# A mixture-of-experts kernel: the row of the sum buffer goes by the parity of the expert's place, one scatter per expert and block

## The chip, the cores and the metric

The kernel runs on one core of one Trainium2 chip. The metric is the device time of one execution in microseconds (us); lower is better.

## The reference

Two layers of a diffusion backbone over 1024 tokens of width 1024 (and 256 context tokens in the first layer's attention), all in float32. Each layer has a token mixer (attention in layer 0, a Fourier mixer in layer 1), and after it a mixture of 64 experts, of which each token takes 8. Cut to the part that the change touches:

```python
def moe_ffn(tok, ...):                       # 1024 tokens x 1024
    wts, top_e = ...                         # 8 experts of 64 for each token, with weights
    for each block of rows of one expert e:  # tokens that chose e, gathered
        xb = tok[rows]
        hb = silu(xb @ w_gate[e]) * (xb @ w_up[e])     # 1024 -> 256
        y = y.at[rows].add((hb @ w_down[e]) * wb[:, None])   # 256 -> 1024, added at the tokens' rows
    return y + shared_expert(tok)
```

So a token's row of `y` is added to eight times, by eight different experts. Two additions to one row of memory must not be under way at once.

## The kernel before

The experts' stage of a layer works through a fixed list of blocks of 128 rows. Each of the 64 experts has a share of rows that is set beforehand (`UNITS`, in units of 32 rows) and a place in a fixed order (`ORDER`). `schedule` packs the shares in that order into T = 71 full blocks in each layer; a block holds rows of one expert or of two, of 28 blocks in each layer those of two. Rows of a share that no token fills are padding: their weight is zero, and their index points at a row beyond the tokens (`DUMMY + p`), which the gather leaves out by its bounds check and which the scatter before the change writes like any other. What an expert has beyond its share goes into overflow blocks at the end, in a hardware loop that runs at least once.

For each block b, these run as a pipeline over five engines:

- VectorE (DVE) builds a one-hot matrix (`onehot`, L1565), from which TensorE (PE) computes the block's token indices and weights (`index`, L1797); DVE turns them into index columns (`indices`, L1580 to L1588).
- GpSimd (POOL) gathers the 128 token rows by an indirect DMA (`gather`, L1530); DVE and ScalarE (ACT) transpose them (L1601, L1758).
- PE multiplies by gate and up (`gate_up`, L1828); ACT and DVE form the hidden rows (L1770, L1606) and DVE transposes them (`spread`, L1616); PE multiplies by down (`down`, L1854).
- DVE writes the target rows (`targets`, L1649) and the weighted result (`weigh`, L1642) into one of two buffers `yo`.
- POOL scatters the 128 rows with an add into the buffer `y_dram` in memory (`add`, L1542). `y_dram` has two rows for each token, and a later stage adds the two. In a block of two experts, the rows of the second go to the odd row, everything else to the even row.

The waits around the scatter: a scatter waits until the one before it has landed (`added`, L1539); `targets` and `weigh` of block b wait until the scatter of block b - 2 has landed, since they write its buffers (L1641, L1647). All of DVE's work is one queue in program order: in the turn of block b it issues `onehot(b + 4)`, the transposition of block b + 2, `hidden(b)`, `spread(b)`, `indices(b + 4)`, `targets(b - 1)` and `weigh(b - 1)`. PE's queue is `gate_up(b)`, `index(b + 4)`, `down(b - 1)`. POOL's is `gather(b + 4)`, then `add(b - 1)`. SyncE (SP) loads the experts' weights, three transfers of 1 MB each, into a ring of four slots (`load_in`, `load_down`), and waits for PE to free a slot.

After the last scatter of a layer, SP loads the sums (`load_sums`, L265), and the rows of the last overflow block are added on PE for the first tiles and scattered for the others (`add_last`, L283).

Of the kernel before, what the change touches and what calls it, by code (L numbers as in the profile page):

```python
# [143 lines left out]
def constants():  # L144
# [27 lines left out]
    wrow = np.where(p[:, None] == 0, first + P, first + FGW - p[:, None])  # L172
    small = np.zeros((P, 16), f)
    small[:, 0] = DUMMY + p
# [4 lines left out]
    for l in range(DEPTH):  # L179
        turns, _, last = schedule(l)  # L180
        small[:, 5 + l] = len(turns) + 1 + p
        small[0, 5 + l] = last[EXPERTS - RING] + 2
    for j in range(1, P // UNIT):
        small[:, 8 + j] = p >= j * UNIT
    return {
# [17 lines left out]
def trunk(nc, A, out):  # L203
# [9 lines left out]
    with ExitStack() as whole:  # L213
# [34 lines left out]
        gather_sems = [[sem(f"gathered_l{l}_{i}") for i in range(2)] for l in range(DEPTH)]  # L248
        scatter_sems = [sem(f"added_l{l}") for l in range(DEPTH)]
        early_sum_in, early_ln_in = sem("early_sum_in"), sem("early_ln_in")  # L250
# [1158 lines left out]
        def experts(layer, place, moving, ids, skey, ring, slots, small, w_in, wd_in, load_in, load_down, expert, spent,  # L1409
                    hot, pad, idx, xg, yo, own_sems, yo_out, early_sums, early_norm):  # L1410
            gathered, added = gather_sems[layer], scatter_sems[layer]
            E = EXPERTS
# [4 lines left out]
            with ExitStack() as ctx:  # L1417
# [3 lines left out]
                w_all = sb("w_all", [P, TABLE])  # L1421
                idx_out = sb("idx_out", [P, 2], U32)
                xT = sb("xT", [P, 2, KT, P])
# [38 lines left out]
                def columns_ready(eng, b):  # L1462
# [15 lines left out]
                with nc.Block(no_gpsimd_drain=True) as block:  # L1478
                    @block.sync
                    def _(sp):  # L1480
# [32 lines left out]
                        sp.wait_ge(added, (n + T - 1) * 16)  # L1513
                        sp.sem_inc(all_added, 1)
# [5 lines left out]
                    @block.gpsimd  # L1520
                    def _(pool):
                        pool.iota(ks[:], [[P, 8]], base=0, channel_multiplier=0,
                                  allow_small_or_imprecise_dtypes=True).then_inc(ks_done, 1)

                        def gather(b, par, lag):
                            pool.wait_ge(idx_done, b + 1)
                            rows_read(pool, b - lag)
                            if not isinstance(b, int):
                                settle(pool, waited)
                            pool.indirect_dma_start(out=xg[:, par], out_offset=None, in_=u_dram,  # L1530
                                                    in_offset=bass.IndirectOffsetOnAxis(ap=idx[:, par:par + 1], axis=0),
                                                    bounds_check=SEQ - 1, oob_is_err=False
                                                    ).then_inc(gathered[par], 16)
# [12 lines left out]
                        for par in range(2):  # L1546
                            pool.wait_ge(yo_out[par], 16 * (NT // 2))
                        gather(AHEAD, AHEAD % 2, 2)
                        for b in range(1, T):
                            if b + AHEAD <= T:  # L1550
                                gather(b + AHEAD, (b + AHEAD) % 2, 2)
                            add(b - 1, (b - 1) % 2)
                        pool.wait_ge(table_in, 16)
                        n = blocks(pool)
                        with pool.Fori(0, n) as i:
                            add(T - 1 + i, 1 - GP)
                            gather(T + 1 + i, GP, 1)

                    @block.vector
                    def _(dve):  # L1560
# [68 lines left out]
                        def weigh_over(b, i):  # L1629
                            dve.wait_ge(left_mm, i + 1)  # L1630
                            dve.wait_ge(added, b * 16)
                            for c in range(2):
# [12 lines left out]
                        def targets(b, par, before):  # L1645

                            at_least(dve, added, before)  # L1647
                            j = 8 + (turns[b][1][3] // UNIT if isinstance(b, int) and len(turns[b]) > 1 else 0)
                            dve.scalar_tensor_tensor(out=idx_out[:, par:par + 1], in0=idx_all[:, ds(b, 1)], scalar=2.0, in1=small[:, j:j + 1],  # L1649
                                                     op0=ALU.mult, op1=ALU.add).then_inc(out_idx, 1)  # L1650

                        def picks(b, i):

                            link = Links(dve, picks_own, i * 4)
                            dve.wait_ge(added, (T - 1) * 16)
                            tiles = EARLY[layer]
# [59 lines left out]
                        for b in range(1, T):  # L1716
# [14 lines left out]
                            if b + AHEAD <= T:  # L1731
                                indices(b + AHEAD, par, 2)
                            targets(b - 1, 1 - par, max(0, b - 2) * 16)
                            weigh(b - 1, 1 - par, max(0, b - 2) * 16)
                        targets(T - 1, 1 - GP, (T - 2) * 16)
                        weigh(T - 1, 1 - GP, (T - 2) * 16)
                        with dve.Fori(0, blocks(dve)) as i:
# [4 lines left out]
                            picks(T + i, i)  # L1742
                            targets(T + i, 1 - GP, (T + i) * 16)
                            weigh_over(T + i, i)
# [591 lines left out]
        def moe(layer, src, w, logits, early_sums, early_norm=None):  # L2336
            with ExitStack() as ctx:
# [5 lines left out]
                slots = sb("slots", [P, 9 * P])  # L2343
                small = sb("e_small", [P, 16])
                hot = mod[:, 2 * D:3 * D].bitcast(BF16).rearrange("p (a t c) -> p a t c", a=2, t=NT)
# [72 lines left out]
```

## Time and profile before

| | |
|---|---|
| median of 3 runs | 2788.69 us (2787.66 to 2790.99) |
| the profiled execution | 2790.57 us |
| its span, first to last instruction | 2788.7 us |
| mean granted TensorE clock | 0.979 |
| PE busy | 2642.1 us (95% of the span) |
| DVE busy | 2028.7 us (73%) |
| ACT busy | 1365.7 us (49%) |
| POOL busy | 503.8 us (18%) |
| moved by DMA | 705.71 MB, 253 GB/s in the mean |
| scatters of blocks (L1542) | 142, 71 in each layer |

Times in the profile are of one execution. The experts' stage of layer 0 runs from about 745 to 1560 us, that of layer 1 from about 1910 to 2739 us. A busy PE in the table isn't PE at its peak, and idle time of an engine that isn't the bottleneck costs nothing.

### The profile page before, as it was taken

How to read it: one execution, taken by the hardware profiler on the slowest of the kernel's cores; microseconds unless marked ns; L12 is line 12 of the kernel's file. 1: busy time of each engine (PE TensorE's matmuls, PEld its weight loads, DVE VectorE, ACT ScalarE, POOL GpSimd, SP SyncE). 2: the span in 40 equal slices, each digit the busy share in tenths (PEclk: the TensorE clock that was granted, in tenths of full speed). 3: DMA queues.
4: the chain of work that ended last, by engine and by line, in shares of the span. 5: the costliest groups of instructions: out<-in, count | busy, mean ns of one | idle time of the engine just before them, and what ended most of it. 6: DMA issues, size and time to landing. Idle time of an engine off the chain costs nothing. (4 is left out here: it accounts for less than half of the span.)

```text
span 2788.7 us, 41585 instructions
## 1 busy us (share of the span) xinstructions
PE 2642.1 (95%) x13706; PEld 1192.6 (43%) x13707; DVE 2028.7 (73%) x5299; ACT 1365.7 (49%) x3174; POOL 503.8 (18%) x404
## 2 busy tenths in 40 slices
PE   7998999999899999999999799998999999999995
PEld 3444666455433433334333374453433334333332
DVE  4996666585588888888787646755887878778865
ACT  1113666343265666666665242423655666666641
POOL 0000000110022222222222211101222222222222
PEclk9999999999999999999999899999999999999998
DMA  9777400201599999999999722017999999998996
GB/s 380 252 267 204 159 17 9 82 31 52 212 348 349 335 314 360 350 368 351 371 319 310 223 99 89 31 53 306 333 303 342 309 377 354 337 370 287 337 327 206
DMA packets 147105, 705.71 MB, mean 253 GB/s; under 512 B 18987, under 2 KB 24363, under 8 KB 94665
## 3 DMA queue, kind: packets, MB, share of 16 engines
q1 hardware_dynamic: 104252, 556.14, 51.1%
q0 software_dynamic: 42336, 144.81, 20.8%
q8 instruction: 110, 1.80, 0.3%
q10 hardware_dynamic: 304, 2.11, 0.2%
q14 instruction: 103, 0.84, 0.1%
HBM read 597.50 MB, written 114.84 MB: 255 GB/s over the span
## 5 line engine op out<-in xcount | busy, mean ns | idle before, releaser
L1758 ACT ACTIVATE xT<-xt_blocks 32x256 f32<-32x256 f32 x2208 | 913.5, 414 | 120.5 <-DVE xt_blocks L1601 93.9
L1828 PE MATMUL exG<-ring,xT 128*32 128x512 f32 (+2 forms) x2352 | 682.8, 596 | 7.8 <-DMA ring<-in_exp_w_up_dram 5.2
L1616 DVE STREAM_TRANSPOSE ex_hT<-ex_h 32x64 f32<-32x64 f32 x2304 | 543.5, 236 | 34.6
L1828 PEld LDWEIGHTS exG<-ring,xT 128*32 128x32 f32 (+2 forms) x2352 | 240.5, 141 | 350.4 <-issue 344.3
L1542 POOL DMA_INDIRECT y_scratch<-wide_w,idx_out x142 | 229.8, 1618 | 826.0 <-DVE idx_out L1649 441.2
L1854 PE MATMUL exD<-ring,ex_hT 128*32 128x512 f32 (+2 forms) x1176 | 358.5, 616 | 5.9 <-DVE wide_w L1642 5.8
L1828 PE MATMUL exG<-wide_w,xT 128*32 128x512 f32 (+2 forms) x1072 | 319.2, 595 | 1.4 <-issue 1.4
L1828 PE MATMUL exG<-wide_t,xT 128*32 128x512 f32 (+2 forms) x1024 | 315.6, 599 | 3.0 <-DVE xT L1595 2.5
L1770 ACT ACTIVATE ex_e<-exG 128x256 f32<-128x256 f32 x142 | 54.5, 384 | 467.8 <-PE exG L1828 463.6
L1530 POOL DMA_INDIRECT wide_t<-u_scratch,idx x144 | 152.1, 1056 | 434.6 <-DVEq L1590 350.0
L1601 DVE STREAM_TRANSPOSE xt_blocks<-wide_t 128x1024 f32<-128x1024 f32 x138 | 171.3, 1241 | 52.5 <-DMA wide_t<-u_scratch,idx 49.9
L1642 DVE SCALAR_TENSOR_TENSOR wide_w<-exD,w_all,mod 128x1024 f32<-128x1024 f32 x142 | 182.3, 1284 | 5.6 <-PE exD L1854 5.0
L1565 DVE TENSOR_TENSOR mod<-place,slots 128x1024 bf16<-128x1024 f32 (+3 forms) x196 | 174.2, 913 | 5.7 <-PEq L234 4.7
L1606 DVE TENSOR_TENSOR ex_h<-ex_e,exG 128x256 f32<-128x256 f32 x142 | 85.0, 599 | 126.8 <-ACT ex_e L1770 121.2
L1854 PEld LDWEIGHTS exD<-ring,ex_hT 128*32 128x32 f32 (+2 forms) x1176 | 116.6, 143 | 135.8 <-issue 134.8
L1828 PEld LDWEIGHTS exG<-wide_w,xT 128*32 128x32 f32 (+2 forms) x1072 | 106.5, 135 | 153.8 <-issue 153.0
L793 DVE TENSOR_REDUCE mx<-pair 128x1 f32<-128x640 f32 (+1 forms) x128 | 100.6, 787 | 94.4 <-PE pair L921 94.4
L1854 PE MATMUL exD<-wide_w,ex_hT 128*32 128x512 f32 (+2 forms) x536 | 164.2, 597 | 0.1
L1854 PE MATMUL exD<-wide_t,ex_hT 128*32 128x512 f32 (+2 forms) x512 | 162.3, 601 | 0.0
L1828 PEld LDWEIGHTS exG<-wide_t,xT 128*32 128x32 f32 (+2 forms) x1024 | 104.7, 137 | 124.4 <-issue 122.3
L1239 ACT ACTIVATE u2T<-mod 32x256 f32<-32x256 f32 x224 | 92.7, 414 | 107.1 <-DVE mod L1113 104.5
L313 POOL TENSOR_TENSOR rstd<-var,halves 128x1 f32<-128x1 f32 x42 | 63.0, 1500 | 439.7 <-DVE var L299 439.7
(362 smaller groups left out, 3273.3 us busy)
## 6 DMA issues: line engine op xcount, KB each, us to landing
ring<-in_exp_w_gate_dram SPq DMA_DIRECT2D x64, 1024.0 KB
ring<-in_exp_w_up_dram SPq DMA_DIRECT2D x64, 1024.0 KB
ring<-in_exp_w_down_dram SPq DMA_DIRECT2D x64, 1024.0 KB
wide_t<-in_exp_w_gate_dram SPq DMA_DIRECT2D x34, 1024.0 KB
wide_t<-in_exp_w_up_dram SPq DMA_DIRECT2D x34, 1024.0 KB
wide_t<-in_exp_w_down_dram SPq DMA_DIRECT2D x34, 1024.0 KB
wide_w<-in_exp_w_gate_dram SPq DMA_DIRECT2D x32, 1024.0 KB
wide_w<-in_exp_w_up_dram SPq DMA_DIRECT2D x32, 1024.0 KB
```

The costliest lines, as they stand in the source:

```text
L793: dve.tensor_reduce(mx[:, p % 2, j:j + 1], halves_of(p, pair[p % 2])[j], AX, ALU.max).then_inc(own, 1)
L1239: last = act.activation(uT[m * UNIT:(m + 1) * UNIT, t % DEEP, :, a * UNIT:(a + 1) * UNIT], parts[a * UNIT:(a + 1) * UNIT, m], ACT.Copy)
L1530: pool.indirect_dma_start(out=xg[:, par], out_offset=None, in_=u_dram, in_offset=bass.IndirectOffsetOnAxis(ap=idx[:, par:par + 1], axis=0) ...
L1542: pool.indirect_dma_start(out=y_dram[layer], out_offset=bass.IndirectOffsetOnAxis(ap=idx_out[:, par:par + 1], axis=0), in_=yo[:, par], in_ ...
L1565: last = dve.tensor_tensor(hot[:, par, :, at:at + n], place[:, :, r:r + 1].to_broadcast([P, NT, n]), slots[:, start:start + n].unsqueeze(1 ...
L1601: dve.transpose(xt[:], xg[:, par]).then_inc(blocks_done, 1)
L1606: dve.tensor_tensor(hid[:, par].rearrange("t (k p) -> t p k", k=FK), e[:].rearrange("t (p k) -> t p k", k=FK), psG[par][:, 1].rearrange("t ...
L1616: last = dve.transpose(hT[m * UNIT:(m + 1) * UNIT, par].rearrange("p (k t) -> p k t", k=FK)[:, :, a * UNIT:(a + 1) * UNIT], hid[a * UNIT:( ...
L1642: dve.scalar_tensor_tensor(out=yo[:, par], in0=psD[:].rearrange("p a b -> p (a b)"), scalar=w_all[:, ds(b, 1)], in1=gate2, op0=ALU.mult, o ...
L1758: last = act.activation(xT[m * UNIT:(m + 1) * UNIT, par, :, a * UNIT:(a + 1) * UNIT], parts[a * UNIT:(a + 1) * UNIT, m], ACT.Copy)
L1828: last = pe.matmul(psG[par][p:p + m], xT[:, par, k, p:p + m], ring[s % RING][:, 0:2, k * FF:(k + 1) * FF], start=k == 0, stop=k == KT - 1)
L1854: last = pe.matmul(psD[p:p + m, c], hT[:, b % 2, k * P + p:k * P + p + m], ring[s % RING][:, 2, k * D + c * 512:k * D + (c + 1) * 512], st ...
```

## The change

The row of the sum buffer no longer goes by the place of the expert within the block, but by the parity of its place s in the order: all rows of expert s go to row `2 * token + s % 2`. Each block of the first 69 is scattered by one indirect DMA for each of its experts: one or two, 96 in all in place of 69. The second of two covers the partitions from 0, and the indices of the first expert's rows are put beyond the bounds. A bounds check, which is new, leaves out all rows at or beyond `2 * SEQ`: these and the padding. A scatter waits only at the first block of its expert, and then for all scatters of experts of the same parity with a lower place, the nearest of them two places ahead; scatters of one expert don't wait for each other. There is one semaphore for each parity of block and parity of expert. The last two blocks and the overflow blocks are scattered whole, as before, each behind everything before it (`add_late`, `late_added`). `targets` writes one index column for each expert of the block, with constants in `small` for each case.

```diff
@@ constants
+        for b in range(2):
+            for s, _, _, start, _ in turns[b - 2]:
+                small[start:, 16 + 2 * l + b] = s % 2
-    for j in range(1, P // UNIT):
-        small[:, 8 + j] = p >= j * UNIT
+    for half in range(2):
+        for j in range(P // UNIT):
+            small[:, 8 + 4 * half + j] = half + 2 * YROWS * (p < j * UNIT)
@@ experts
+                def scatters(par, half, before_turn=T - 2, before_expert=E):
+
+                    return sum(1 for b in range(par, before_turn, 2) for s, *_ in turns[b] if s % 2 == half and s < before_expert)
+
+                def weighted_rows_free(eng, b):
+
+                    for half in range(2):
+                        at_least(eng, added[b % 2][half], 16 * scatters(b % 2, half, before_turn=b))
+
+                def all_scattered(eng):
+
+                    for par in range(2):
+                        for half in range(2):
+                            eng.wait_ge(added[par][half], 16 * scatters(par, half))
@@ add, on POOL
                             pool.wait_ge(y_done, b + 1)
                             pool.wait_ge(out_idx, b + 1)
-                            at_least(pool, added, b * 16)
+                            for j, (s, _, _, at, n) in enumerate(turns[b]):
+                                if first[s] == b:
+                                    for q in range(2):
+                                        at_least(pool, added[q][s % 2], 16 * scatters(q, s % 2, before_expert=s))
+                                pool.indirect_dma_start(out=y_dram[layer],
+                                                        out_offset=bass.IndirectOffsetOnAxis(ap=idx_out[0:at + n, par, j:j + 1], axis=0),
+                                                        in_=yo[0:at + n, par], in_offset=None, bounds_check=2 * SEQ - 1, oob_is_err=False,
+                                                        compute_op=ALU.add).then_inc(added[par][s % 2], 16)
+
+                        def add_late(b, par, landed):
+
+                            pool.wait_ge(y_done, b + 1)
+                            pool.wait_ge(out_idx, b + 1)
+                            at_least(pool, late_added, landed)
                             if not isinstance(b, int):
                                 settle(pool, waited)
-                            pool.indirect_dma_start(out=y_dram[layer], out_offset=bass.IndirectOffsetOnAxis(ap=idx_out[:, par:par + 1], axis=0),
-                                                    in_=yo[:, par], in_offset=None, compute_op=ALU.add).then_inc(added, 16)
+                            pool.indirect_dma_start(out=y_dram[layer], out_offset=bass.IndirectOffsetOnAxis(ap=idx_out[:, par, 0:1], axis=0),
+                                                    in_=yo[:, par], in_offset=None, bounds_check=2 * SEQ - 1, oob_is_err=False,
+                                                    compute_op=ALU.add).then_inc(late_added, 16)
@@ POOL's queue
-                            add(b - 1, (b - 1) % 2)
+                            if b < T - 1:
+                                add(b - 1, (b - 1) % 2)
+                        all_scattered(pool)
+                        add_late(T - 2, GP, 0)
@@ targets, weigh, on DVE
-                        def weigh(b, par, before):
+                        def weigh(b, par):
                             dve.wait_ge(d_mm, b + 2)
-                            at_least(dve, added, before)
+                            weighted_rows_free(dve, b)
-                            at_least(dve, added, before)
-                            j = 8 + (turns[b][1][3] // UNIT if isinstance(b, int) and len(turns[b]) > 1 else 0)
-                            dve.scalar_tensor_tensor(out=idx_out[:, par:par + 1], in0=idx_all[:, ds(b, 1)], scalar=2.0, in1=small[:, j:j + 1],
-                                                     op0=ALU.mult, op1=ALU.add).then_inc(out_idx, 1)
+                            weighted_rows_free(dve, b)
+                            for j, (s, _, _, at, _) in enumerate(turns[b][0:1 if b >= T - 2 else 2]):
+                                c = 8 + 4 * (s % 2) + at // UNIT if b < T - 2 else 16 + 2 * layer + b - (T - 2)
+                                last = dve.scalar_tensor_tensor(out=idx_out[:, par, j:j + 1], in0=idx_all[:, b:b + 1], scalar=2.0, in1=small[:, c:c + 1],
+                                                                op0=ALU.mult, op1=ALU.add)
+                            last.then_inc(out_idx, 1)
```

In the overflow loop, and in SP's and DVE's waits for the end of the stage, counts of `added` are replaced by counts of `late_added` in the same places.

## Rows read from the trace of the kernel before

**Rows 1.** The page: busy time of two engines, and the chain's shares by line.

```profile
PE 2642.1 (95%) x13706; PEld 1192.6 (43%) x13707; DVE 2028.7 (73%) x5299; ACT 1365.7 (49%) x3174; POOL 503.8 (18%) x404
...
DMA y_scratch<-wide_w,idx_out 11%; PE exG L1828 10%; PE exD L1854 5%; DMA ring<-in_exp_w_up_dram 0%; DVE ex_hT L1616 0%; DMA wide_w<-y_scratch 0%; PE exI L1797 0%; DMA y_scratch<-wide_w,last_idx 0%; DVE mod L1565 0%; DMA wide_t<-y_scratch 0%; DVE fx L1963 0%; PE sumY L276 0%; POOL z_rstd L1940 0%; DVE ex_h L1606 0%; POOL z_ss L1938 0%
```

**Rows 2.** Windows: length, busy time by engine, clock, DMA share, GB/s.

```profile
core 0: us, PE busy (x) PEld busy (x) DVE busy (x) ACT busy (x) POOL busy (x), PEclk, DMA share, GB/s
880.00:1100.00 220.00, 220.00 (x1328) 85.43 (x1320) 182.93 (x552) 140.53 (x342) 53.63 (x41) 1.00 0.98 338
...
2420.00:2520.00 100.00, 97.44 (x609) 37.63 (x608) 79.65 (x241) 61.98 (x151) 22.35 (x18) 1.00 1.02 367
```

**Rows 3.** PE's waits in 1130 to 1510 us and 2330 to 2530: total, times, longest.

```profile
PE exI L1797 <- DVE mod L1565: 8.1, 11, 2.1
...
PE exI L1797 <- DVE mod L1565: 5.5, 7, 1.3
```

**Rows 4.** The chain of waits in layer 1: start, length, what.

```profile
2387.83 11.10 DMA y_scratch<-wide_w,idx_out
...
2411.21 6.73 DMA y_scratch<-wide_w,idx_out
```

**Rows 5.** Timeline around the scatter of 2387.83 us: start, length, instruction, idle before it.

```profile
2387.06 0.16 DVE L1649 SCALAR_TENSOR_TENSOR idx_out<-idx_all,e_small 128x1 uint32<-128x1 f32 x1 [2.90 <-DMA y_scratch<-wide_w,idx_out]
...
2387.83 1.59 POOL L1542 DMA_INDIRECT y_scratch<-wide_w,idx_out  x1 [8.30 <-DVE idx_out L1649]
...
2389.69 0.36 PE L1797 MATMUL exI<-moving,mod 128*32 128x6 bf16 x32 [1.30 <-DVE mod L1565]
2389.72 1.03 POOL L1530 DMA_INDIRECT wide_t<-u_scratch,idx  x1 [0.30 <-issue]
```

**Rows 6.** Timeline of DVE, `hidden` (one instruction for each block).

```profile
884.64 0.61 DVE L1606 TENSOR_TENSOR ex_h<-ex_e,exG 128x256 f32<-128x256 f32 x1 [1.48 <-ACT ex_e L1770]
...
1208.32 0.60 DVE L1606 TENSOR_TENSOR ex_h<-ex_e,exG 128x256 f32<-128x256 f32 x1 [1.17 <-ACT ex_e L1770]
...
1520.20 0.60 DVE L1606 TENSOR_TENSOR ex_h<-ex_e,exG 128x256 f32<-128x256 f32 x1 [1.85 <-ACT ex_e L1770]
...
2367.33 0.61 DVE L1606 TENSOR_TENSOR ex_h<-ex_e,exG 128x256 f32<-128x256 f32 x1
...
2535.83 0.60 DVE L1606 TENSOR_TENSOR ex_h<-ex_e,exG 128x256 f32<-128x256 f32 x1 [0.16 <-ACT ex_e L1770]
```

**Rows 7.** DMA of 1130 to 1510 us (first two), then of 1100 to 1130.

```profile
DMA packets 23557, 134.19 MB, mean 353 GB/s; under 512 B 3074, under 2 KB 3074, under 8 KB 11314
...
q0 software_dynamic: 9792, 33.76, 34.7%
...
DMA packets 1987, 11.52 MB, mean 384 GB/s; under 512 B 278, under 2 KB 278, under 8 KB 887
```

**Rows 8.** One group of 1130 to 1510 us: count, busy, mean ns, idle before.

```profile
L1542 POOL DMA_INDIRECT y_scratch<-wide_w,idx_out x34 | 54.2, 1596 | 274.8 <-DVE idx_out L1649 220.0 <-DMA y_scratch<-wide_w,idx_out 28.8 <-DVE wide_w L1642 9.6
```

**Rows 9.** Timeline of DVE and POOL at the end of layer 1.

```profile
2706.50 0.16 DVE L1649 SCALAR_TENSOR_TENSOR idx_out<-idx_all,e_small 128x1 uint32<-128x1 f32 x1 [3.79 <-DMA y_scratch<-wide_w,idx_out]
...
2714.02 1.28 DVE L1642 SCALAR_TENSOR_TENSOR wide_w<-exD,w_all,mod 128x1024 f32<-128x1024 f32 x1
2714.55 1.55 POOL L1542 DMA_INDIRECT y_scratch<-wide_w,idx_out  x1 [5.71 <-DVE idx_out L1649]
```

**Rows 10.** The chain of waits at the end of layer 1.

```profile
2721.46 6.61 DMA y_scratch<-wide_w,idx_out
...
2728.83 6.48 DMA y_scratch<-wide_w,idx_out
...
2736.33 10.34 DMA wide_w<-y_scratch
...
2747.47 6.84 DMA y_scratch<-wide_w,last_idx
```

**Rows 11.** PE's waits in 2000 to 2320 us, those for weights.

```profile
PE exG L1828 <- DMA ring<-in_exp_w_up_dram: 5.2, 1, 5.2
```

More of the change, by code:

```diff
@@ L172, in constants @@
     wrow = np.where(p[:, None] == 0, first + P, first + FGW - p[:, None])
-    small = np.zeros((P, 16), f)
+    small = np.zeros((P, 20), f)
     small[:, 0] = DUMMY + p
@@ L248, in trunk @@
         gather_sems = [[sem(f"gathered_l{l}_{i}") for i in range(2)] for l in range(DEPTH)]
-        scatter_sems = [sem(f"added_l{l}") for l in range(DEPTH)]
+        scatter_sems = [[[sem(f"added_l{l}_{par}{half}") for half in range(2)] for par in range(2)] for l in range(DEPTH)]
+        late_sems = [sem(f"late_added_l{l}") for l in range(DEPTH)]
         early_sum_in, early_ln_in = sem("early_sum_in"), sem("early_ln_in")
@@ L1410, in experts @@
                     hot, pad, idx, xg, yo, own_sems, yo_out, early_sums, early_norm):
-            gathered, added = gather_sems[layer], scatter_sems[layer]
+            gathered, added, late_added = gather_sems[layer], scatter_sems[layer], late_sems[layer]
             E = EXPERTS
@@ L1421, in experts @@
                 w_all = sb("w_all", [P, TABLE])
-                idx_out = sb("idx_out", [P, 2], U32)
+                idx_out = sb("idx_out", [P, 2, 2], U32)
                 xT = sb("xT", [P, 2, KT, P])
@@ L1512, in _ @@
                                 sp.dma_start(early_norm[:, j], A[name][layer, 1:2].to_broadcast([P, D])).then_inc(norm_in, 16)
-                        sp.wait_ge(added, (n + T - 1) * 16)
+                        sp.wait_ge(late_added, (n + 1) * 16)
                         sp.sem_inc(all_added, 1)
@@ L1555, in _ @@
                         with pool.Fori(0, n) as i:
-                            add(T - 1 + i, 1 - GP)
+                            add_late(T - 1 + i, 1 - GP, (i + 1) * 16)
                             gather(T + 1 + i, GP, 1)
@@ L1630, in weigh_over @@
                             dve.wait_ge(left_mm, i + 1)
-                            dve.wait_ge(added, b * 16)
+                            dve.wait_ge(late_added, (i + 2) * 16)
                             for c in range(2):
@@ L1637, in weigh_over, with targets, targets_over @@
                             last.then_inc(y_done, 1)
-                        def weigh(b, par, before):
+                        def weigh(b, par):
                             dve.wait_ge(d_mm, b + 2)
-                            at_least(dve, added, before)
+                            weighted_rows_free(dve, b)
                             dve.scalar_tensor_tensor(out=yo[:, par], in0=psD[:].rearrange("p a b -> p (a b)"), scalar=w_all[:, ds(b, 1)], in1=gate2,
                                                      op0=ALU.mult, op1=ALU.mult).then_inc(y_done, 1)
-                        def targets(b, par, before):
-                            at_least(dve, added, before)
-                            j = 8 + (turns[b][1][3] // UNIT if isinstance(b, int) and len(turns[b]) > 1 else 0)
-                            dve.scalar_tensor_tensor(out=idx_out[:, par:par + 1], in0=idx_all[:, ds(b, 1)], scalar=2.0, in1=small[:, j:j + 1],
+                        def targets(b, par):
+                            weighted_rows_free(dve, b)
[4 more added lines that the diff above has]
+                            last.then_inc(out_idx, 1)
+                        def targets_over(b, i):
+                            dve.wait_ge(late_added, (i + 2) * 16)
+                            dve.scalar_tensor_tensor(out=idx_out[:, 1 - GP, 0:1], in0=idx_all[:, ds(b, 1)], scalar=2.0, in1=small[:, 8:9],
                                                      op0=ALU.mult, op1=ALU.add).then_inc(out_idx, 1)
@@ L1654, in picks @@
                             link = Links(dve, picks_own, i * 4)
-                            dve.wait_ge(added, (T - 1) * 16)
+                            dve.wait_ge(late_added, 16)
                             tiles = EARLY[layer]
@@ L1732, in _ @@
                                 indices(b + AHEAD, par, 2)
[L1733 to L1736, printed above, removed]
+                            targets(b - 1, 1 - par)
+                            weigh(b - 1, 1 - par)
+                        targets(T - 1, 1 - GP)
+                        weigh(T - 1, 1 - GP)
                         with dve.Fori(0, blocks(dve)) as i:
@@ L1742, in _ @@
                             picks(T + i, i)
-                            targets(T + i, 1 - GP, (T + i) * 16)
+                            targets_over(T + i, i)
                             weigh_over(T + i, i)
@@ L2343, in moe @@
                 slots = sb("slots", [P, 9 * P])
-                small = sb("e_small", [P, 16])
+                small = sb("e_small", [P, 20])
                 hot = mod[:, 2 * D:3 * D].bitcast(BF16).rearrange("p (a t c) -> p a t c", a=2, t=NT)
```

## The prediction

> **What bounds the kernel now.** I began with the page. PE is busy for 95% of the span, so PE looks like the bound; but the chain that ended last runs for 11% of the span, about 300 us, through the scatters of blocks and not through PE [rows 1]. A chain through a transfer that lies beside a busy PE says that two things take almost the same time. So the second view was the windows: in 880 to 1100 us PE is never idle, in 2420 to 2520 us it is idle for 2.6 of 100 us, and in both the DMA engines are busy all the time, with 338 and 367 GB/s [rows 2]. The third was PE's waits in such later stretches: all for `onehot` on DVE, 8.1 us in layer 0 and 5.5 us in layer 1 [rows 3]. DVE isn't full there (80 of 100 us [rows 2]), so something holds it up, and the timeline shows what: at 2387.06 us DVE has stood for 2.90 us at `targets` until a scatter landed; the next scatter goes out 0.77 us later, and PE waits 1.30 us for the `onehot` that stands behind `targets` and `weigh` in DVE's queue [rows 5]. The chain gives the price of one link: 11.10 us from issue to landing, and 6.73 us for one at 2411.21 [rows 4].
>
> The rate is read from `hidden`, which runs once for each block. From 884.64 to 1208.32 us there are 30 blocks, 10.79 us each; from 1208.32 to 1520.20 there are 28, 11.14 us each; in layer 1 from 2367.33 to 2535.83 there are 15, 11.23 us each [rows 6]. I take 10.79 us as PE's own period: PE has no gap in that stretch [rows 2]. A link of the scatters' chain, 11.10 us and 0.77 us to the next, is longer. The two buffers hide the difference for the first half of a stage, then it comes out at PE.
>
> **The change part by part.**
>
> *The wait.* A scatter waits for experts two places ahead in place of the block before. By the schedule 30 waits in layer 0 and 33 in layer 1 still end at the block directly before, out of 69 blocks; such blocks come at most three in a row. For them a link stays at 11.87 us (11.10 and 0.77), a loss of 1.1 us against PE's period each, 3.3 us after three; between them the scatters run ahead again, and the buffers, which are free two periods (21.6 us) after, cover it. What the chain costs today is then removed: in layer 0 between 8.1 us (PE's waits) and 9.8 us (311.9 less 28 x 10.79), in layer 1 between 5.5 and 6.7 us (168.5 less 15 x 10.79) [rows 3, 6]. I take 9 and 6. Queued behind the waiting scatter on POOL is the next gather; the extra waits on two semaphores stand where one stood.
>
> *The end of layer 1.* Block 69's weighted rows are begun at 2714.02 us and take 1.28, but POOL at that moment issues block 68, at 2714.55, because scatter 67 has just landed; blocks 69 and 70 follow at 2721.46 and 2728.83 and take 6.6 and 6.5 us [rows 9, 10]. DVE had stood 3.79 us for the same reason at 2706.50 [rows 9]. Without the lag, block 68 leaves when it is weighed, some 8 us earlier, block 69 leaves at about 2715.8, lands at 2722.4, block 70 lands 0.7 + 6.5 us later at 2729.6, in place of 2735.3. The loads of the sums (10.34 us) and the last scatter (6.84 us) follow directly [rows 10], so the end moves by 5.7 us; 6 taken, bounds 0 (something else holds the loads) and 7 (one whole scatter). In layer 0 I take nothing: the chain doesn't pass through its last scatters, its overflow block ends on PE.
>
> *No rows of padding.* In 1130 to 1510 us there are 34 scatters [rows 8] and 34 gathers. Packets from 512 B to 8 KB are 11314 - 3074 = 8240, 242 for each pair; 128 are the scatter's, so the gather, which leaves padding out already, moves 114 [rows 7]. The scatter will move 114 too: 14 of 242 rows less. The queue's share is 34.7% of 380 us, 3.88 us a block [rows 7]; 14 of 242 rows are 0.22 us, and 0.29 us if a scattered row costs two gathered ones. It is time of the DMA engines, not of PE: it counts as cover for the step above, and at nothing by itself.
>
> *More scatters.* 27 more in each layer. POOL takes 1.59 us for one and 0.3 before the next [rows 5, 8]: 1.9 us in a block that has two. POOL's work in a block is a gather and 1.4 scatters, about 4 of 10.79 us: hidden behind PE. If every one came to stand on the path: 27 x 1.9 = 51 us a layer.
>
> *More indices.* One more `targets`, 0.16 us [rows 5], in 27 blocks of a layer. It stands ahead of `weigh`; DVE is idle for 37 of 220 us where PE sets the pace, 1.8 us a block [rows 2]. Hidden; 27 x 2 x 0.16 = 9 us if it isn't.
>
> The sum: 9 + 6 + 6 = 21 us, and I leave 1 us for what the remaining links of one block cost. The profiled execution took 2790.57 us, so 2770.6 on its scale; it stood 1.9 us above the median, which gives 2768.7 us.
>
> **What the weight loads allow.** PE at its own pace in the dense stretches needs 11.2/10.79, 4% more transfer than now. In 1100 to 1130 us the DMA engines moved 384 GB/s, against 353 in 1130 to 1510 [rows 7] and 367 in 2420 to 2520 [rows 2]; 353 x 1.03 = 364 and 367 x 1.04 = 382, less some 1% for padding. It fits, and in layer 1 only just.
>
> **The rivals.**
>
> *The engines are full (partial gain).* The DMA share is 1.02 [rows 2], and the scatter that took 6.73 us [rows 4] says that the other 4 us are the weights beside it. If so, the order of scatters is worth little and only the padding counts: 28 x 0.22 + 15 x 0.22 = 9.5 us, and the end of layer 1 with 0 to 6. That gives 2773 to 2779. The Trainium skill (DMA: Bandwidth & Descriptors, "Queues, rings and completion order") says that a DMA engine takes turns between the queues it has work for; by that a second scatter in the same queue gets no more turns than the first, and the time would come out in this range. For it: no slice of the stretch with the engines at rest. Against: 384 GB/s, and one scatter in flight leaves its queue empty from its landing to the next issue.
>
> *Nothing (within 0.2%).* The freed time is given back at weights that come late, block by block, since every 1 MB load shares the engines. The loads would have to be late by 21 us in both layers together; in 2000 to 2320 us the largest such wait is 5.2 us [rows 11]. 2786 to 2791.
>
> *Weights later than now (slower).* Two scatters in flight take time of the engines from the loads of the next expert, and PE waits at `gate_up` in place of `down`. The place is a run of blocks with two experts each, where one block needs 6 MB. The price there is half of the queue's 3.88 us, 2 us for each such block: 28 blocks a layer, 56 x 2 = 112 us at most, 2 us in a fifth of them 22. It decides from 21 us on; at half of them 56 - 21 gives 2824. Against it: the same rows have to be moved in the same time, only earlier.
>
> *Every scatter costs its own time (slower).* If the queue takes one scatter after the other, the 51 us a layer from above come in, less the gain: about 2870. The Trainium skill (the same page, "Anatomy of one DMA — SWDGE (gpsimd) path") gives about 2 us fixed for each such DMA, most of it the confirmation of the last write; as an estimate 54 x 2 = 108 us, which would give about the same. The rows show no such fixed part by itself, and the two scatters of a block don't wait for each other.
>
> **How the numbers follow.** The forecast, a gain of 16 to 28 us, has 0.52; the partial gain 0.24; nothing 0.13; slower 0.11, of which late weights 0.08. A measurement tells from no change what is over 0.2%, 5.6 us. So faster has 0.76, same 0.13, slower 0.11. The range: below, 21 us and both weight waits of this kind gone (some 7 us) give 2761; above, it takes in the partial gain and most of "nothing", up to 2786, which leaves out about 2 in 10. The likeliest case's own range is 2761 to 2773.
>
> **What would show it.** Right: the period of `hidden` near 10.8 us up to the end of both stages; PE's waits for `onehot` in the two stretches gone; the chain through PE and no longer through L1542; the gap at `targets` below 1 us; about 1 in 17 rows fewer in POOL's queue; the sums of layer 1 loaded about 6 us sooner after the last `down`. Wrong: PE's waits for `in_exp_w` weights over 10 us in a layer, periods that stay at 11.2 with `targets` waiting still, or a scatter that takes over 14 us in the median of dense stretches.

## The result and the profile after

The kernel takes 2772.76 us (median of 5 runs, 2769.84 to 2776.99) where it took 2790.93 (5 runs beside it, 2787.66 to 2791.06): a ratio of 0.9939, interval [0.9925, 0.9954], 18.2 us less. The forecast was 2768.7 us, faster. The profiled execution after took 2773.77 us with a span of 2771.9, which is 16.8 us less than the span before.

From the page, busy time and the chain that ended last, which answer to [rows 1]:

```profile
PE 2639.3 (95%) x13704; PEld 1193.3 (43%) x13707; DVE 2035.3 (73%) x5353; ACT 1365.6 (49%) x3174; POOL 602.1 (22%) x458
...
PE sumY L279 0%; PE sumY L281 0%; DVE fx L2008 0%; POOL z_rstd L1985 0%; POOL z_ss L1983 0%; ACT f_dead L2028 0%; DVE fz L1995 0%; DVE fz L2001 0%; ACT z_nmean L2026 0%; DVE pairs L1990 0%; DVEq L108 0%; ACTq L1961 0%; DVEq L2006 0%; DVEq L2000 0%
```

PE has the same work. POOL issues 54 more scatters and is busy 98 us more, 22% of the span. The chain no longer holds a single scatter; but followed back from the end it breaks off at 2727.73 us, just before the first sum on PE, so it says nothing of the experts' stages. What holds there is read from the waits below.

The windows, which answer to [rows 2] (the middle three cut layer 0's late stretch into three):

```profile
880.00:1100.00 220.00, 220.00 (x1328) 85.71 (x1320) 184.17 (x560) 140.76 (x342) 69.10 (x49) 1.00 0.98 336
1130.00:1260.00 130.00, 130.00 (x659) 51.67 (x658) 108.89 (x333) 84.03 (x204) 39.91 (x29) 1.00 1.01 356
1260.00:1390.00 130.00, 130.00 (x757) 52.60 (x759) 109.52 (x335) 84.06 (x204) 39.97 (x29) 1.00 1.01 363
1390.00:1510.00 120.00, 115.43 (x614) 44.34 (x607) 92.74 (x291) 73.83 (x180) 36.71 (x26) 0.97 0.94 334
2420.00:2520.00 100.00, 100.00 (x640) 38.74 (x632) 83.83 (x254) 63.03 (x153) 32.94 (x24) 1.00 0.97 346
```

PE is never idle where it was short of work before (100.00 of 100 us against 97.44), and the DMA engines move no more than then (346 GB/s against 367). One window falls out: in 1390 to 1510 us PE loses 4.57 us. The timeline of `hidden` finds the block, and gives the periods that answer to [rows 6]:

```profile
1208.51 0.60 DVE L1643 TENSOR_TENSOR ex_h<-ex_e,exG 128x256 f32<-128x256 f32 x1 [1.15 <-ACT ex_e L1815]
...
1391.65 0.60 DVE L1643 TENSOR_TENSOR ex_h<-ex_e,exG 128x256 f32<-128x256 f32 x1 [1.44 <-ACT ex_e L1815]
...
1409.53 0.62 DVE L1643 TENSOR_TENSOR ex_h<-ex_e,exG 128x256 f32<-128x256 f32 x1 [8.25 <-ACT ex_e L1815]
...
1527.27 0.61 DVE L1643 TENSOR_TENSOR ex_h<-ex_e,exG 128x256 f32<-128x256 f32 x1 [4.46 <-ACT ex_e L1815]
...
2369.61 0.61 DVE L1643 TENSOR_TENSOR ex_h<-ex_e,exG 128x256 f32<-128x256 f32 x1 [1.11 <-ACT ex_e L1815]
...
2531.60 0.63 DVE L1643 TENSOR_TENSOR ex_h<-ex_e,exG 128x256 f32<-128x256 f32 x1 [1.20 <-ACT ex_e L1815]
```

From 1208.51 to 1391.65 there are 17 blocks of 10.77 us, from 2369.61 to 2531.60 there are 15 of 10.80. Behind the 17 blocks stands one of 17.88 us, to 1409.53, and then it is 10.7 again. PE's waits in 745 to 1560 us, in 1880 to 2330 and in 2330 to 2760 (total, times, longest), which answer to [rows 3, 11] (exI is `index`, which waits for `onehot`; exG is `gate_up`; exX is the transposition of gathered rows):

```profile
PE exI L1842 <- DVE mod L1602: 8.2, 2, 5.3
...
PE exG L1873 <- issue: 4.6, 1, 4.6
...
PE exG L1873 <- issue: 5.8, 3, 3.2
...
PE exG L1873 <- DMA ring<-in_exp_w_up_dram: 1.2, 1, 1.2
...
PE exX L1862 <- DMA wide_t<-u_scratch,idx: 3.5, 1, 3.5
```

The two waits for `onehot` that are left in layer 0 are not those of [rows 3]: 2.9 us is at 759.05 us, beside the layer's first block, and 5.3 at 860.21, beside its tenth, and both stood in the kernel before as well (2.88 and 5.28); behind them there is none. Layer 1 has the same two. What came up is `gate_up` waiting for its weights, put down to "issue": 12.6 us in both layers with the smaller waits of this kind, where the kernel before had 9.6, all in layer 1. And there is one wait for a gather at the end of layer 1.

The DMA engines and the group of scatters in 1130 to 1510 us, which answer to [rows 7, 8]:

```profile
DMA packets 24689, 133.55 MB, mean 351 GB/s; under 512 B 4449, under 2 KB 4449, under 8 KB 12361
...
q0 software_dynamic: 10827, 32.42, 33.4%
...
L1563 POOL DMA_INDIRECT y_scratch<-wide_w,idx_out x48 | 80.8, 1684 | 28.1 <-issue 19.6 <-DMA y_scratch<-wide_w,idx_out 6.3 <-DVE wide_w L1679 1.8
```

48 scatters stand in place of 34, and POOL waits 6.3 us for an earlier one where it waited 28.8 directly and 220 behind `targets`, which itself waited. DVE's wait at `targets` in this window, before and after:

```profile
DVE idx_out L1649 <- DMA y_scratch<-wide_w,idx_out: 22.5, 20, 3.3
...
DVE idx_out L1687 <- DVE idx L1625: 7.7, 34, 0.6
```

`targets` now waits 0.6 us at most, and for DVE's own `idx`. Rows from 512 B to 8 KB are 12361 - 4449 = 7912 in place of 8240, 4% less, with one block more in the window. Over the whole run, by the two pages, there are 2010 fewer, 14 for each of 142 blocks.

The first and the last `hidden` of the 71 scheduled blocks in each layer (the overflow block behind them isn't counted), four lines of before and three of after, whose fourth is the one of 1527.27 us above:

```profile
762.52 0.61 DVE L1606 TENSOR_TENSOR ex_h<-ex_e,exG 128x256 f32<-128x256 f32 x1
1530.67 0.61 DVE L1606 TENSOR_TENSOR ex_h<-ex_e,exG 128x256 f32<-128x256 f32 x1 [4.47 <-ACT ex_e L1770]
1930.21 0.60 DVE L1606 TENSOR_TENSOR ex_h<-ex_e,exG 128x256 f32<-128x256 f32 x1
2708.57 0.61 DVE L1606 TENSOR_TENSOR ex_h<-ex_e,exG 128x256 f32<-128x256 f32 x1 [0.69 <-ACT ex_e L1770]
...
761.60 0.60 DVE L1643 TENSOR_TENSOR ex_h<-ex_e,exG 128x256 f32<-128x256 f32 x1
1924.24 0.60 DVE L1643 TENSOR_TENSOR ex_h<-ex_e,exG 128x256 f32<-128x256 f32 x1
2693.14 0.62 DVE L1643 TENSOR_TENSOR ex_h<-ex_e,exG 128x256 f32<-128x256 f32 x1 [4.99 <-ACT ex_e L1815]
```

Where the 16.8 us of span came from, by these times, before less after: up to the first one 762.52 - 761.60 = 0.9; in layer 0, first to last, 768.15 - 765.67 = 2.5; between the layers 399.54 - 396.97 = 2.6; in layer 1, 778.36 - 768.90 = 9.5; from the last one to the end 80.1 - 78.8 = 1.3.

These are two single executions, and parts of a few us are within the spread between executions. A later run, the sums after the gather, has the changed kernel's scheduled stages unchanged: there layer 0 takes 761.40 us, layer 1 771.11, and between the layers it is 392.59. The first `hidden` comes between 761.2 and 765.9 us over all runs, so the 0.9 us show no effect of the change.

### The profile page after: what moved, and what is told of

It reads as the page before. It is cut to its first block and busy times, and to the rows that moved or that the text cites. A ratio compares the mean times of both kernels' runs of the same rounds, so it can differ in the third digit from the quotient of the medians.

```text
span 2771.9 us, 42140 instructions
## 1 busy us (share of the span) xinstructions
PE 2639.3 (95%) x13704; PEld 1193.3 (43%) x13707; DVE 2035.3 (73%) x5353; ACT 1365.6 (49%) x3174; POOL 602.1 (22%) x458
## 5 line engine op out<-in xcount | busy, mean ns | idle before, releaser
L1563 POOL DMA_INDIRECT y_scratch<-wide_w,idx_out x192 | 320.6, 1670 | 142.3 <-issue 79.8
L1873 PE MATMUL exG<-wide_w,xT 128*32 128x512 f32 (+2 forms) x1072 | 325.0, 601 | 9.2 <-issue 9.2
## 6 DMA issues: line engine op xcount, KB each, us to landing
wide_w<-in_exp_w_gate_dram SPq DMA_DIRECT2D x32, 1024.0 KB, 10.3
```

The lines of the kernel that those rows point to most:

```text
L1873: last = pe.matmul(psG[par][p:p + m], xT[:, par, k, p:p + m], ring[s % RING][:, 0:2, k * FF:(k + 1) * FF], start=k == 0, stop=k == KT - 1)
```

## The experiments

Each kernel was timed in five rounds beside the kernel before; its ratio is to that. The first three take the change apart.

**The padding alone.** The kernel before, with only the rows of padding left out of its scatter:

```
-   in_=yo[:, par], in_offset=None, compute_op=ALU.add).then_inc(added, 16)
+   in_=yo[:, par], in_offset=None, bounds_check=2 * SEQ - 1, oob_is_err=False, compute_op=ALU.add).then_inc(added, 16)
```

> The kernel before with the bounds check on its one scatter for each block, so that padding is left out, and every wait as before. If the wait for the scatter directly before is what the change removes, a link of the chain gets shorter by about 0.2 us only and the period of the late stretches goes from 11.14 and 11.23 us to about 10.9 to 11.0; a gain of 4 to 10 us, 2780 to 2786. If the engines' load is the cause and the order of scatters is worth little, this alone gives the change's time, 2770 to 2776, with periods of 10.8 us.

Measured: 2785.16 us (12 runs), 0.998 [0.997, 0.999], some 5 us less. Its runs spread from 2777.4 to 2791.4 us, and the one profiled took 2791.15, so its trace can't show where 5 us come from. It does show that the chain still binds. PE's waits in layer 0 and in layer 1:

```profile
PE exI L1797 <- DVE mod L1565: 16.8, 15, 5.3
...
PE exI L1797 <- DVE mod L1565: 13.6, 10, 5.2
```

Less the 8.2 us of each layer's first blocks, that is 8.6 and 5.4 us, what [rows 3] had (8.1 and 5.5). The median lies in the range that was expected if the order is the cause; the periods don't: in layer 0's late stretch they are 11.2 us in this execution, as before, and not 10.9 to 11.0. Fewer rows don't shorten the link enough.

**The order alone.** The changed kernel, which again sends its padding rows, to the spare rows of the buffer:

```
-   bounds_check=2 * SEQ - 1, oob_is_err=False,
+   bounds_check=2 * YROWS - 1, oob_is_err=False,     # in both scatters
```

> The changed kernel with the bound raised to the end of the buffer, so that only the rows of the other expert are left out and padding is scattered as in the kernel before. If the wait is the cause, periods stay at 10.8 us and the gain is 10 to 17 us, 2773 to 2780; the waits for weights may grow by some us, since 14 rows more a block pass through the engines. If padding is the cause, 2785 to 2791, with PE's waits for onehot back.

Measured: 2782.04 us (7 runs), 0.9968 [0.9957, 0.9979], 9 us less, between the two ranges that were expected. The periods are 10.8 us as after, without a wait for `onehot`; but the waits for weights are longer. Those in layer 0, then those in layer 1:

```profile
PE exG L1873 <- issue: 6.4, 2, 5.8
...
PE exG L1873 <- issue: 5.0, 2, 3.2
PE exG L1873 <- DMA ring<-in_exp_w_up_dram: 4.3, 4, 2.0
...
PE exG L1873 <- DMA wide_t<-in_exp_w_up_dram: 1.7, 1, 1.7
```

With 1.4 us more for `wide_w`'s weights and 0.3 us in layer 0 these are 19.1 us, against 12.6 in the changed kernel (13.0 in the sums after the gather, with the same stages); and the way from the last `hidden` to the end takes 81.6 us in place of 78.8. That is 9.3 us, about the 7.5 us by which this profiled span, 2779.4 us, is the longer one. By the medians the order alone gives 9 us, the padding alone 5 and both 18; by the intervals of the ratios 6 to 12, 3 to 8 and 13 to 21, so that both give more together than in sum is not shown. What the traces point to is where a row less counts once the scatters no longer bind: at the loads of weights.

**More scatters without the order.** The changed kernel, in which a scatter waits for all scatters of earlier blocks:

```
-   if first[s] == b:
-       for q in range(2):
-           at_least(pool, added[q][s % 2], 16 * scatters(q, s % 2, before_expert=s))
+   for q in range(2):
+       for half in range(2):
+           at_least(pool, added[q][half], 16 * scatters(q, half, before_turn=b))
```

> The changed kernel, with one scatter for each expert and no padding, but every scatter waits for all scatters of the blocks before it. If the distance of two is the cause, the chain is back: periods of 10.9 to 11.2 us in the late stretches, 2780 to 2790, as the kernel before with padding left out, within 4 us. If each scatter costs its own time in the queue, the 27 more of a layer show here, where they stand on the chain: over 2795. If the order is worth nothing, 2770 to 2776.

Measured: 2826.27 us (4 runs), 1.0122 [1.0106, 1.0138], 36 us slower than before, in the range that was expected if each scatter costs its own time. The chain is back too: the periods are 11.5 us in layer 0's late stretch and 11.4 in layer 1's. POOL's timeline at one block with two experts:

```profile
1262.47 1.36 POOL L1563 DMA_INDIRECT y_scratch<-wide_w,idx_out  x1 [9.36 <-DVE idx_out L1687]
1264.14 1.58 POOL L1563 DMA_INDIRECT y_scratch<-wide_w,idx_out  x1 [0.31 <-issue]
...
1275.24 1.58 POOL L1563 DMA_INDIRECT y_scratch<-wide_w,idx_out  x1 [8.16 <-DVE idx_out L1687]
```

The second scatter goes out 1.67 us after the first, and the next block can't go before it has landed: a link of 12.77 us. Against the padding alone, whose blocks have one scatter each, the profiled span is 2829.3 - 2789.3 = 40 us longer for 54 more scatters, 0.74 us each. So the cost that the rival "every scatter costs its own time" spoke of is there, if smaller than 1.9 us; the wait for two places ahead keeps it off the path.

**How long the link is, and why.** Both kernels with half of the down weights' columns not loaded (except for each layer's first four experts), a sixth of all weights less; the result of layer 0 is another one by this, and layer 1's routing with it:

```
-   load_down(sp, ex, s % RING)
+   load_down(sp, ex, s % RING, D)
...
+   def load_down(sp, ex, r, n=FK * D):
+       sp.dma_start(ring[r][:, 2, 0:n], down[ds(ex, 1)].rearrange("a p n -> (a p) n")[:, 0:n]).then_inc(wd_in[r], 16)
```

> The changed kernel, in which all but each layer's first four loads of the down weights bring half of their columns only, so that a sixth of the experts' weights isn't moved and the result is another. If PE's remaining waits for weights come from how long the loads take, they go, and the time falls by 8 to 14 us against the changed kernel, 2759 to 2765. If they come from the order of issue alone, some 3 us at most, 2769 to 2773.

> The kernel before with the same halved down loads, with the same part left out. If a scatter takes 11 us because the weights move beside it, a link falls to some 9.5 to 10.5 us, under PE's 10.8 us a block: the period of the late stretches is 10.8 us with the wait for the scatter before still in place, 2768 to 2778. If a link is long by itself (its own rows, its confirmation), periods stay at 11.1 and over, 2786 to 2791.

Measured: 2923.14 us (5 runs), 1.0474 [1.046, 1.0489], and 2929.45 (5 runs), 1.0499 [1.0485, 1.0512]. These totals missed every expectation and say nothing of the weights: the other routing of layer 1 brings six more overflow blocks of 27 to 29 us, with the loads that the schedule otherwise hides, in both kernels. What can be read is the scheduled stage, where blocks and order are the same. In the kernel before with lighter loads, `hidden` and PE's waits of layer 0:

```profile
1210.67 0.60 DVE L1606 TENSOR_TENSOR ex_h<-ex_e,exG 128x256 f32<-128x256 f32 x1 [1.28 <-ACT ex_e L1770]
...
1511.95 0.61 DVE L1606 TENSOR_TENSOR ex_h<-ex_e,exG 128x256 f32<-128x256 f32 x1 [4.29 <-ACT ex_e L1770]
```

```profile
PE exI L1797 <- DVE mod L1565: 8.2, 2, 5.3
```

The DMA engines in 1130 to 1510 us, and the scatters of that window from issue to landing, in this kernel and then in the padding alone:

```profile
DMA packets 24202, 120.97 MB, mean 318 GB/s; under 512 B 3160, under 2 KB 3160, under 8 KB 15746
...
DMA to landing us min/median/max: 6.2/10.2/14.5
...
DMA to landing us min/median/max: 6.3/10.5/12.6
```

28 blocks of 10.76 us, and no wait for `onehot` behind the layer's first blocks, though each scatter still waits for the one before. The engines move 318 GB/s in place of 353 [rows 7]. A scatter takes 9.8 us in the mean (median 10.2), against 10.3 (10.5) in the padding alone; the trace of the kernel before lists no landings for its scatters. With 0.77 us to the next issue [rows 5] that is 10.5 and 11.1 us, on either side of PE's 10.8. From first to last `hidden` layer 0 takes 759.13 us in this kernel and 759.81 in the changed one, layer 1 759.91 and 763.18: with this room on the engines the order of the scatters is worth nothing. So it was the weights beside it that made the link longer than PE's period. In the changed kernel with lighter loads PE's waits for weights fall from 12.6 to 4.9 us and the two stages together are 11.6 us shorter than after, within the 8 to 14 that were expected if these waits come from how long the loads take.

**The loads by time.** The late weights have a plain suspect: SP issues the next expert's gate and up behind its own wait for the slot of the present one's down. The changed kernel with the loads sorted by the time at which their slots come free:

```
+   loads = sorted((2 * last_turn[s - RING] + 3 * down, s, down) for s in range(RING, E) for down in range(2))
-   for s in range(RING, E):
+   for _, s, down in loads:
```

> The changed kernel with another order in SyncE's queue: the weight loads are issued in the order in which their waits come true (gate and up of the next expert ahead of the down weights of this one, where its slot is free by then). In the profile of the changed kernel PE waits 4.6 us for weights at 1399.6 us and 3.2 at 2120.9, with lower granted clock after it, some 12 us of longer blocks in all. If these loads are late because they were issued behind a wait for a later event, the two stalls go and the time falls by 6 to 12 us against the changed kernel, 2761 to 2767. If they are late because the DMA engines are full, nothing moves, 2770 to 2776.

Measured: 2772.87 us (6 runs), 0.9934 [0.9921, 0.9946], as the changed kernel, where 6 to 12 us less were expected if the order of issue is the cause. The block of 17.88 us now takes 10.83, and layer 0's last `hidden` comes 6.1 us sooner: the ring's gate and up loads for it are issued at 1361.33 and 1361.76 us, where the changed kernel issued them at 1374.29 and 1374.72, behind a down load that waited until 1373.18. But in layer 1 there is now another wait:

```profile
PE exD L1902 <- DMA ring<-in_exp_w_down_dram: 9.2, 2, 6.3
```

Down weights come late instead, in two blocks of 18.58 and 16.53 us. For that block the suspect is right, and the remedy moved the lateness from gate and up to down.

**The sums after the gather.** At the end of layer 1 in the changed kernel, POOL, SP and PE (timelines):

```profile
2700.82 1.56 POOL L1575 DMA_INDIRECT y_scratch<-wide_w,idx_out  x1 [10.33 <-DVE idx_out L1687]
2707.91 1.56 POOL L1575 DMA_INDIRECT y_scratch<-wide_w,idx_out  x1 [5.54 <-DMA y_scratch<-wide_w,idx_out]
2717.64 1.06 POOL L1550 DMA_INDIRECT wide_t<-u_scratch,idx  x1 [8.16 <-DVEq L1627]
...
2713.94 1.41 SPq L270 DMA_DIRECT2D wide_w<-y_scratch  x3
...
2724.19 1.09 PE L1862 MATMUL exX<-ident,wide_t 128*128 128x128 f32 x8 [3.47 <-DMA wide_t<-u_scratch,idx]
2728.05 2.08 PE L279 MATMUL sumY<-wide_w 128*128 128x512 f32 x2 [2.77 <-DVE pairs L1990]
```

The last blocks' scatters go out early and the three loads of sums start at 2713.94; then the gather of the overflow's next place comes to lie beside them, PE waits 3.47 us for it, and the sums on PE start only behind that. The experiment lets the later two loads wait for this gather:

```
    for i, t in enumerate(EARLY[layer]):
+       if i == 1:
+           sp.wait_ge(gathered[GP], (GB + 1 + n) * 16)
        load_sums(sp, layer, t, early_sums[i], i)
-   sp.wait_ge(gathered[GP], (GB + 1 + n) * 16)
```

> The changed kernel, with all but the first of the early loads of the sums issued after the last gather has landed. In the changed kernel PE waits 3.5 us at the end of layer 1 for that gather, which is issued 3.7 us after 3 MB of loads. If these loads are what holds it up, the wait falls under 1 us and the first matmul on the sums starts some 3 us sooner; what comes of it at the end is 0 to 3 us, since the last scatter has to wait for the same loads. If the gather is slow for another reason, the wait stays at 3 us or more.

Measured: 2769.86 us (6 runs), 0.9926 [0.9913, 0.9938], 3 us under the changed kernel, with intervals that overlap. PE's wait for the gather is gone, but PE's first matmul on the sums comes 34.9 us after the last `hidden`, as in the changed kernel, and not 3 us sooner, and the end isn't sooner either: 79.4 us from the last `hidden`, against 78.8. POOL's last scatter:

```profile
2729.05 1.58 POOL L288 DMA_INDIRECT y_scratch<-wide_w,last_idx  x1 [9.56 <-DMA wide_w<-y_scratch]
```

It now waits for the sums that were held back, and PE's clock was lower in this run's overflow block, 0.84 granted in 2690 to 2715 us against 1.00. What the gather alone costs is not shown by this run, since the lower clock can have taken what it gave. Two things are: the trace of the padding alone, with the order of before, has the same wait, 3.4 us, so it isn't the change's alone; and the end takes 78.8 to 81.6 us in all traces of kernels that load all weights, the old order's 80.1 and 80.8 among them.

**Loads only where it pays, and the sums.** The same, with gate and up ahead of down only where one block frees the slots of both (12 places in layer 0, 15 in layer 1):

```
+   free = lambda s: last_turn[s - RING]
+   loads = sorted((s + (1 - 0.5 * (s < E - 1 and free(s) != free(s + 1)) + 0.1) * down, s, down) for s in range(RING, E) for down in range(2))
+   for _, s, down in loads:
```

> The changed kernel with the loads of the sums as in the run before it, and the gate and up loads of the next expert moved ahead of the down load of this one only where one block frees both slots (12 places in layer 0, 15 in layer 1), in place of wherever their waits come true first. If the new waits for down weights of the earlier reordering came from loads that were moved ahead without need, they go while the stall of block 59 in layer 0 stays away: 2760 to 2768. If each such move takes from the down weights what it gives to the next expert, 2769 to 2775.

Measured: 2764.68 us (5 runs, 2763.97 to 2766.94), 0.9911 [0.9898, 0.9924]: 8 us under the changed kernel, and its slowest run is below the fastest of that. From first to last `hidden` layer 0 takes 760.73 us and layer 1 764.38, which is 4.9 and 4.5 us less than after (0.7 and 6.7 less than in the sums after the gather, with the same stages as after); the longest wait for weights is 1.9 us. The time lies in the first range that was expected. This is the best version of all, and all its runs lie below those of the sums after the gather, the fastest of which took 2767.03, though the intervals of the two ratios overlap. Against the 759.13 and 759.91 us that the kernel before takes with light loads, 6 us are left in both layers together.

## Why the prediction was right

**The diagnosis held.** PE's waits for `onehot` in the two stretches are gone, the period is 10.8 us to the end of both stages but for blocks whose weights come late, and scatters hardly wait for scatters. Of the signs, "the chain through PE" can't be read, since the chain after ends behind the stages. The light loads show the reason that the prediction took from two rows: a link is longer than PE's period because of the weights beside it; with a sixth of the weights less it isn't, and the order of the scatters is worth nothing.

**The total was in part luck.** 18.2 us came where 20 were forecast, but not from the terms as they were sized. By the two profiles layer 0's stage gave 2.5 us where 9 were forecast, layer 1's 9.5 for 6, the end 1.3 for 6, and 3.5 came where nothing was forecast. The misses cancelled.

**The wait, layer 0 (9 us).** From block 1208.51 to the last one the stage is 322.35 - 318.76 = 3.6 us shorter, and 1.1 us longer up to it; without the excess of the one long block, 17.88 - 10.8 = 7.1 us, the first would be 10.7. In the loads by time, where that block isn't late, the same stretch takes 311.7 us, 10.6 less than before. So the wait was sized right, and 7 us of it were given back at late weights, the rival "weights later than now" at a third of the 21 us from which it decides.

**The wait, layer 1 (6 us).** From the thirty-first block on, 438.42 us became 431.05: 7.4 us (431.61 in the sums after the gather). Another 2.1 us came from the first thirty blocks, where blocks with late weights ran 10.2 us over their period (18.49 us of one [rows 11], 13.35 of another) and now run 8.5 over it, in four blocks; I had foreseen no gain there, and in the sums after the gather it is 0.4.

**The end of layer 1 (6 us): the term that was mis-sized.** The first half of the step came out: from the last `hidden` to the loads of the sums it was 2735.40 - 2708.57 = 26.83 us and is 2713.94 - 2693.14 = 20.80, 6.0 us less. The end moved by 1.3. "The loads of the sums and the last scatter follow directly, so the end moves" was the wrong half: the chain of [rows 10] was the last one by little, and PE's way through the overflow is the next. Before, PE's first matmul on the sums waited for their loads:

```profile
2740.36 1.10 PE L274 MATMUL sumY<-wide_w 128*128 128x512 f32 x2 [3.19 <-DMA wide_w<-y_scratch]
```

After, it waits for `pairs`, as the line of 2728.05 us above shows. The first `pairs`, which opens the sums on PE, comes 34.63 us after the last `hidden` in place of 30.95, 3.5 us of it PE's wait for the gather (36.19 in the padding alone, with the same wait). Freeing the gather didn't bring the rest, in a run with a lower clock; what would is open.

**Padding (nothing by itself).** Wrong: with the old order it is worth 5 us, on top of the new one 8 to 9, there by the traces in fewer waits for weights; that the second is more than the first is not clear of the intervals. I had named it cover, and cover was what was short. The rival "the engines are full" was half true: it gave the padding 9.5 us, about what it has on top of the order, but the order little, and that alone is worth 9. The 14 rows a block were right (2010 over 142 blocks).

**More scatters, more indices (nothing).** Right, as long as the order stands: POOL at 22%, DVE at 84% of the window. On the chain the 54 scatters cost 40 us and the change would have been a loss. The Trainium skill (DMA: Bandwidth & Descriptors, "Anatomy of one DMA — SWDGE (gpsimd) path") gives 2.0 us fixed and bytes at 436 GB/s, as an estimate 3.2 us for the 512 KB of 128 rows. The rows disagree: scatters with little else on the engines took 6.48 to 6.61 us [rows 10] (the engines moved 81 GB/s then, theirs included), and an added one on the chain 0.74 us; the measurement decides.

**Between the layers** 2.6 us came that no step had; 1.8 of them lie in layer 0's overflow, from the last `hidden` to `pairs` (34.97 and 33.20 us). What shortened it was not tried; the other traces have 392.6 to 399.0 us between the layers.

## What to carry to other kernels

Where a serial chain of transfers and an engine take almost the same time per step, ask what else is on the engines: the chain can be loosened by its order or by giving the transfers room, and the gain of the first ends where the next load is late. Splitting one transfer into two pays only together with an order that keeps the second off the chain. Before a gain at the end of a chain is counted, look for the next chain behind it: here 6 us sooner at a load were 1.3 us at the end.

## What was not expected of the hardware

A wait of PE can cost more than its length. After 4.57 us of idle time the first matmuls of the long block took 1.03 to 1.08 us in place of 0.59, and the granted clock was 0.50, the 1.2 GHz level, before it was back at 2.4 GHz. PE's first matmul behind the wait, and the windows behind it:

```profile
1399.56 1.03 PE L1873 MATMUL exG<-wide_w,xT 128*32 128x512 f32 x1 [4.57 <-issue]
```

```profile
1399.50:1403.80 4.30, 4.24 (x20) 1.13 (x24) 1.78 (x3) 0.00 (x0) 1.89 (x1) 0.50 0.92 245
1404.50:1409.00 4.50, 4.50 (x46) 1.24 (x38) 0.00 (x0) 0.00 (x0) 0.00 (x0) 1.00 0.28 70
```

So 4.57 us of late weights made the block 7.1 us longer. In layer 1 a wait of 3.20 us, at 2120.91 us, made its block 15.78 us long, 5.0 over the period, with 0.57 granted in the 3.2 us behind it. It need not be so: in the sums after the gather the same block of layer 0 waits 3.90 us, the clock stays at 1.00 granted, and the block is 14.79 us long, 4.0 over the period:

```profile
1401.96 0.59 PE L1874 MATMUL exG<-wide_w,xT 128*32 128x512 f32 x1 [3.90 <-issue]
```

A price for late weights that counts the wait alone can be too low; which way it goes differs between executions of the same stage.
